# First loads of a two-block transformer on three DMA queues, and fewer products of zeros

**Trace summary.** How to read it: one execution, slowest core, us unless ns; L and a number is a source line. 1 busy time by engine, 2 the same in 40 slices (tenths; PEclk the granted TensorE clock), 3 DMA queues, 4 the chain that set the end, 5 groups by cost and what they waited for, 6 DMA issues and landing times.

```text
span 1116.0 us, 24969 instructions
## 1 busy us (share of the span) xinstructions
PE 1077.0 (97%) x10736; PEld 819.0 (73%) x10736; DVE 874.7 (78%) x1130; ACT 633.1 (57%) x792; POOL 90.5 (8%) x104
## 2 busy tenths in 40 slices
PE   6999999999999999999999999999999999999996
PEld 5677777688788577777778785877758877597773
DVE  4789699788787885554667967999966886799994
ACT  1544344463466554444367555877755755687771
POOL 1114621043000110000000000000000000000000
PEclk9899999999999999999999999999999999999998
DMA  9999799754556578554546226499993523579981
GB/s 340 370 371 373 278 316 359 247 177 160 189 187 229 195 254 305 194 184 167 175 143 237 94 77 231 184 378 416 414 315 107 183 89 108 222 263 396 416 363 39
DMA packets 134717, 271.94 MB, mean 244 GB/s; under 512 B 9428, under 2 KB 98104, under 8 KB 126296
## 3 DMA queue, kind: packets, MB, share of 16 engines
q1 hardware_dynamic: 124248, 231.79, 58.1%
q0 software_dynamic: 7904, 29.25, 7.3%
q10 hardware_dynamic: 2464, 9.44, 2.2%
HBM read 269.41 MB, written 1.05 MB: 242 GB/s over the span
## 4 chain that ended last, share of the span: by engine, by line
PE 81%; DVE 10%; ACT 4%; DMA 3%; issue 2%; ACTq 0%; DVEq 0%; SPq 0%
PE ps L750 67%; PE ps L1625 3%; DVE wlo L469 3%; DMA area<-in_w_ada_dram 2%; PE ps L1673 1%; PE ps L892 1%; PE ps L902 1%; DVE area L2841 1%; PE ps L910 1%; PE ps L1278 1%; PE ps L1247 1%; PE ps L1087 1%; DVE bnst L2282 1%; ACT area L1776 1%; PE ps L1308 1%
## 5 line engine op out<-in xcount | busy, mean ns | idle before, releaser
L469 DVE SCALAR_TENSOR_TENSOR wlo<-raw,whi 128x2048 f16<-128x2048 f32 (+4 forms) x212 | 466.0, 2231 | 36.6 <-ACT whi L444 36.0
L444 ACT ACTIVATE whi<-raw 128x2048 f16<-128x2048 f32 (+4 forms) x212 | 385.2, 1850 | 25.8 <-DMA raw<-in_w_ffn_in_dram 10.2
L750 PE MATMUL ps<-uhi,whi 128*128 128x256 f16 (+2 forms) x1328 | 329.6, 260 | 2.2 <-DVE ulo L2308 2.0
L750 PE MATMUL ps<-uhi,wlo 128*128 128x256 f16 (+2 forms) x1328 | 329.4, 260 | 0.0
L750 PE MATMUL ps<-ulo,whi 128*128 128x256 f16 (+2 forms) x1328 | 329.4, 260 | 0.0
L750 PE MATMUL ps<-whi,hreg 128*128 128x512 f16 (+1 forms) x656 | 205.0, 381 | 0.0
L750 PE MATMUL ps<-area,whi 128*128 128x96 f16 (+2 forms) x2168 | 155.0, 210 | 0.0
L750 PEld LDWEIGHTS ps<-area,whi 128*128 128x128 f16 (+2 forms) x2168 | 145.4, 99 | 11.7 <-issue 5.6
L750 PE MATMUL ps<-area,wlo 128*128 128x96 f16 (+2 forms) x1084 | 149.4, 210 | 0.0
L750 PEld LDWEIGHTS ps<-uhi,whi 128*128 128x128 f16 (+1 forms) x1328 | 130.3, 98 | 23.5 <-issue 8.9
L750 PEld LDWEIGHTS ps<-ulo,whi 128*128 128x128 f16 (+1 forms) x1328 | 130.2, 98 | 15.6 <-issue 1.9
(11 more groups left out here) (358 smaller groups left out, 1324.6 us busy)
## 6 DMA issues: line engine op xcount, KB each, us to landing
raw<-in_exp_w_gate_up_dram SPq DMA_DIRECT2D x64, 1024.0 KB, 8.4
raw<-in_w_ffn_in_dram SPq DMA_DIRECT2D x44, 1024.0 KB, 7.5
raw<-in_w_in_dram SPq DMA_DIRECT2D x34, 1024.0 KB, 7.0
area<-in_w_ada_dram POOLq DMA_DIRECT2D x48, 512.0 KB, 7.1
raw<-in_w_ffn_out_dram SPq DMA_DIRECT2D x22, 1024.0 KB, 7.6
raw<-in_exp_w_down_dram SPq DMA_DIRECT2D x22, 1024.0 KB, 9.2
raw<-in_w_out_dram SPq DMA_DIRECT2D x12, 1024.0 KB, 4.9
x<-in_exp_w_down_dram SPq DMA_DIRECT2D x6, 1024.0 KB, 10.1
```

The source lines that it names most:

```text
L444: act.activation(whi[:, u.slot, 0:n], raw[:, u.slot, 0:n], ACT.Copy, scale=SW)\
L469: dve.scalar_tensor_tensor(out=wlo[:, u.slot, 0:n], in0=raw[:, u.slot, 0:n], scalar=SW, in1=whi[:, u.slot, 0:n], op0=ALU.mult, op1=ALU.sub ...
L750: last = pe.matmul(o, st, mv, start=start and i == 0, stop=stop and i == 2, skip_group_check=True)
```

**Starting point.**

| | before |
|---|---|
| median of 3 runs | 1117.71 us (1115.54 to 1119.74) |
| profiled execution | 1117.76 us |
| span in the profile | 1116.0 us |
| TensorE products busy | 1077.0 us (97%) |
| VectorE busy | 874.7 us (78%) |
| ScalarE busy | 633.1 us (57%) |
| granted TensorE clock, mean | 0.99 |

**Computes.**

```python
cond = jax.nn.silu(c)
h = x
for l in range(DEPTH):
    mod = cond @ w_ada[l] + b_ada[l]
    sh1, sc1, gt1, sh2, sc2, gt2, sh3, sc3, gt3 = [
        m[:, None, :] for m in jnp.split(mod, N_MOD, axis=-1)]
    u = modulate(rmsnorm(h, g_norm_ffn1[l]), sh1, sc1)
    h = h + 0.5 * gt1 * swiglu(u, w_ffn1_in[l], w_ffn1_out[l])
    ...
```

**Patch.** ScalarE's queue keeps pieces 0 and 1 of both blocks, x between them, and gets the second feed-forward unit at its end. GpSimd's queue gets pieces 3 and 2 of both blocks. SyncE's queue keeps the small tables, and the first unit moves ahead of the positions, sinks and router bias. The lo part of the first unit moves ahead of the last two sums of block 1 on VectorE. TensorE issues 4, 0 and 4 products of zeros where it issued 12, 16 and 5.

```diff
-        def ada_first(eng, b):
+        def ada_first(eng, b, js):
-            for j in (0, 3, 1, 2):
+            for j in js:
                 eng.dma_start(first_w[b][j], w_ada[:, 2 * j:2 * j + 2, b * D:(b + 1) * D]).then_inc(ada_in[b][j], 16)
+        def fetch(eng, u, src):
+            k, n = src.shape[1], src.shape[2]
+            eng.dma_start(raw[:, u.slot, 0:k * n].rearrange("p (k n) -> p k n", k=k), src).then_inc(raw_in[u.slot], 16)
...
+            load(Unit(ffn1.u0), ffn1.src("a", 0))
             sp.dma_start(posi, a["positions"][0].partition_broadcast(P)).then_inc(rows_in, 16)
...
             def phase(ph):
-                load(Unit(ph.u0), ph.src("a", 0))
-                load(Unit(ph.u0 + 1), ph.src("b", 0))
                 if ph is ffn1:
                     sp.wait_ge(ada_sum, 6)
                     sp.wait_ge(ada_pe, 1)
+                else:
+                    load(Unit(ph.u0), ph.src("a", 0))
+                    load(Unit(ph.u0 + 1), ph.src("b", 0))
...
+            ada_first(pool, 0, (3, 2))
             link(pool.memset(acc, 0.0))
             pool.dma_start(acc[0:1, :], a["b_ada"][:, M_GT1:M_SH3]).then_inc(acc_row, 16)
+            ada_first(pool, 1, (3, 2))
             pool.wait_ge(ada_pe, 2)
...
-            stay_warm(12, 1)
+            stay_warm(4, 1)
             transposes(0)
-            ada_direct(1, 2)
-            stay_warm(5, 1)
+            ada_direct(1)
+            stay_warm(4, 1)
...
-            ada_first(act, 0)
+            ada_first(act, 0, (0, 1))
             for t in range(TT):
                 act.dma_start(x[:, t, :], a["x"][0, t * P:(t + 1) * P, :]).then_inc(x_in, 16)
             act.wait_ge(vec_t, 1)
             act.activation(cond[:, :], ps[:, 3, 0:8], ACT.Silu).then_inc(cond_made, 1)
-            ada_first(act, 1)
+            ada_first(act, 1, (0, 1))
+            act.wait_ge(lo_made, Unit(ffn1.u0 + 1).count(1 - RING))
+            fetch(act, Unit(ffn1.u0 + 1), ffn1.src("b", 0))
...
-            ada_first_sums(1, (0, HALF, D), range(2, 6))
+            ada_first_sums(1, (0, HALF, D), range(2, 4))
             lo_part(dve, Unit(0))
+            ada_first_sums(1, (0, HALF, D), range(4, 6))
```

More of the change, by code:

```diff
@@ L559, in load @@
                 sp.wait_ge(lo_made, u.count(1 - RING))
-                k, n = src.shape[1], src.shape[2]
-                sp.dma_start(raw[:, u.slot, 0:k * n].rearrange("p (k n) -> p k n", k=k), src).then_inc(raw_in[u.slot], 16)
+                fetch(sp, u, src)
             sp.dma_start(cstack[0:8, :], a["c"][0].rearrange("(r n) -> r n", n=P)).then_inc(const_in, 16)
```

**After the run.** Run time went up by 0.55%.

The changed kernel takes 1123.76 us (median of 9 runs, 1121.42 to 1124.17) against 1117.71 us: the ratio is 1.0055, with a 95% interval of 1.0043 to 1.0067. It is slower by about 6 us.

A forecast was written before the change was run, and what follows sets the result against it. Bound by transfers: pieces, x and two units make 24.6 + 6.4 = 31 us, plus some 2 us start; one unit moved back saves about 3.2 us, sums end at 37.4 us. No change that matters: 1117.5 us, range 1113.5 to 1121.5.

The forecast's parts named there:

- The pieces should be in near 31 us: Loads at the start: with the second weight unit behind the pieces, about 3.2 us of transfers leave the front.
- If [the first unit] lands with the pieces at 30.5 us: VectorE's block 1 sums: hi part 1.91, lo part 2.29, last sums 2.73 us then end at 37.4 us, against 36.8 before.
- I give their loss under 1 us: TensorE's products at 39.42 us, slow already (four in 1.89 us): fewer zeros were to cost under 1 us.
- The products of zeros taken away cost TensorE nothing on this chain: TensorE, chain of waits up to the first feed-forward product: removing products of zeros was claimed to cost nothing.
- The strongest way to a slower kernel: First unit starved until both queues drain, landing near 34 us; sums at 41 us, TensorE colder: about 1123 us; slower, 0.12.
- The gain that was expected from the queues: Start of the kernel: about 3.2 us of transfers leave the front, pieces in near 31 us instead of 34 us.

**Why the prediction was wrong.**

The main cause: in front of VectorE's last two sums of the modulation's second block stands the lo part of the first weight unit, which VectorE makes once the unit has landed and ScalarE has made its hi part; and that unit comes late (the hi part starts at 32.94 us). VectorE idles 3.57 us for it, and the sums end at 39.82 us; with the lo part put back behind them, on the same loads, they ended at 34.57 us and the kernel took 1118.72 us in place of 1123.76 us. Moving the lo part alone, in the otherwise unchanged kernel, cost all of it: 1123.8 us. Moving it and taking the products of zeros away, without the three queues, cost no more: 1124.11 us. On the three queues it needs the missing products of zeros to hurt: with the zeros back and the lo part still ahead the kernel took 1118.53 us.

- **"The pieces should be in near 31 us"**: right, even a little cautious. The pieces are the eight 1 MB loads of modulation weights, and in the changed kernel none of their packets started after 30 us. With the lo part put back, VectorE's last five sums ran from 29.13 to 34.57 us without a wait, 2.2 us earlier than the 36.81 us of the kernel before.
- **"If [the first unit] lands with the pieces at 30.5 us"**: this step failed. The forecast took transfers in bulk, bytes over the speed of sixteen engines. The queues take turns by packets, though, and the unit's packets are a quarter of the pieces' (1 KB against 4 KB): beside two queues of pieces it moved 0.13 MB in 3 us where it had moved 0.25 MB beside one. Behind the pieces the second unit, which the change had put at the end of ScalarE's queue, took turns with it as well (590 and 591 packets from 30 to 33 us). The hi part began at 32.94 us, so hi part, lo part and last sums ended at 39.82 us, not 37.4 us. The packet counts show the turns; how much of the 2.4 us the pieces cost and how much the second unit no run separates.
- **"I give their loss under 1 us"**, of the products of zeros: this failed as well. From the last sum to the opening products, the zeros in front of the first weights, took 2.61 us before (36.81 to 39.42) and 5.06 us after (39.82 to 44.88), 2.45 us more. Between the two stands the adding up, 16 products of one column that add VectorE's sums over the partitions: at a granted clock of 0.50, the 1.2 GHz level, it took 3.57 us instead of 1.95 us, with the zeros behind it at half pace too. The forecast looked at the opening products, slow before already, and not at the adding up in front of them. TensorE stood idle for 3.08 us just before, but the missing zeros alone were enough for the half pace: the clock had reached 0.50 ahead of that idle stretch, and with the lo part put back, where there was none, the adding up took 3.41 us; with the zeros back and the sums as late it took 1.95 us. With the 3.01 us by which the sums ended later this makes 3.01 + 2.45 = 5.46 us, the shift of the first weight product (43.35 to 48.80 us).
- **"The products of zeros taken away cost TensorE nothing on this chain"**: true only in part. On the three queues with the lo part last, taking them away changed nothing that can be measured (1118.72 against 1118.85 us). Taken away alone from the kernel before they cost 0.32% (1120.48 us): the direct products of the second block, which TensorE makes straight from a piece, needed 6.83 us at half pace, and TensorE became the last to be ready.
- **"The strongest way to a slower kernel"**, a starved first unit, sums near 41 us, a colder TensorE and 1123 us: in the main this is what happened (32.94 us, 39.82 us, 1123.76 us). Anything slower by over 0.5% was given 12%: the wait was priced by bandwidth and not from the row in which 1 MB had already needed 23 us.
- **The gain that was expected from the queues** went to TensorE's order of work. With the queues changed alone the sums ended at 34.55 us, but the last piece of the modulation's first block and the small tables came later (the sums of that block ended at 20.95 us in the changed kernel, at 17.88 us before; the table transposes began at 21.57 us against 15.93 us), so TensorE's zeros began at 25.05 us instead of 21.37 us and it added up from 38.67 us on. That kernel took 1118.85 us, 0.19% more than before.

The Trainium skill, "TensorE: Matmul & The Clock Gate", section "What's actually happening", says that the idle array is clocked at 1.2 GHz. The trace agrees: after 4.72 us without work, with the lo part moved alone, five products of 512 columns took 2.29 us, and 1.24 us before that gap.

What is not settled by these runs is the last 0.5 to 1 us: the medians differ by 6.05 us, the profiled spans by 5.2 us. Part of that is the choice of the execution: the profiled one of the changed kernel took 1123.05 us, 0.7 us under its median.

**What to carry to other kernels.**

Before an operation is put in front of another on an in-order engine, look in the timeline when its input lands, and not at its own duration: here a lo part of 2.29 us delayed the sums by 5.25 us (34.57 to 39.82 us). In these traces a transfer that shared the engines with queues of larger packets got an equal share of packets and not of bytes, so its wait is priced by packets. And parts of a change that hide each other can't be judged one at a time: moving the lo part and taking 25 products of zeros away each looked free on three queues (1118.53 and 1118.72 us against 1118.85 us with the queues alone), and both together cost 5 us.

**What the runs showed of the hardware that was not expected.**

- Three queues with work got 134, 130 and 131 packets in the same 3 us, two queues 240 and 244, though the packets held 4 KB on some and 1 KB on another.
- TensorE's clock fell to its lower level while TensorE was busy, too. In the changed kernel 32 products of one column, 4.02 us without zeros among them, ended at 1.2 GHz: the four zeros behind them took 1.87 us. In the kernel before, with 16 zeros among the same products, five zeros behind them took 1.24 us.
- The granted clock of a profile can read 1.00 where TensorE is at half pace. With the lo part moved and zeros taken away on two queues it reads 1.00 from 34 to 50 us, while two products of 256 columns lay 0.21 us apart, as they do in the other traces at 0.50. Two windows of TensorE in that run, and two products of it:

```profile
36.00:40.00 4.00, 2.51 (x8) 1.00 1.10 348
40.00:50.00 10.00, 9.81 (x32) 1.00 1.06 377
```

```profile
49.99 0.42 PE L750 MATMUL ps<-ulo,whi 128*128 128x256 f16 x1
50.20 0.42 PE L750 MATMUL ps<-uhi,wlo 128*128 128x256 f16 x1
```

The start-to-start time of equal products is the surer sign.
